# One-core two-block network: first mixer's banks, state-space states in pairs, and the order of work at the stage borders

### What does this kernel compute?

```python
def first_block(x, mem, positions, ...):           # once
    h = rmsnorm(x, norm_mix_g)
    c_q, c_kv, k_r, u_ssm, x_q, gate_logits = split_combined(h @ w_in)
    y_a = mla_branch(c_q, c_kv, k_r, ...) @ w_o_mla
    y_b = s5_branch(u_ssm, ...) @ w_o_ssm
    y_c = cross_branch(x_q, mem, ...) @ w_o_cross
    gates = sigmoid(gate_logits + b_gate)
    x = x + (gates[0] * y_a + gates[1] * y_b + gates[2] * y_c) @ w_out
    g_ff, v_ff = split(causal_dwconv(rmsnorm(x, norm_ffn_g) @ w_up, conv_w, conv_b))   # 2 x 2816 channels, 3 taps
    return x + (silu(g_ff) * v_ff) @ w_down

def s5_branch(u, ...):                             # 32 groups of 16 channels, 64 complex states each
    bu_re, bu_im = einsum('blgc,gnc->blgn', u, bb_re), einsum('blgc,gnc->blgn', u, bb_im)
    s_re, s_im = associative_scan(_ssm_combine, (a_re, a_im, bu_re, bu_im), axis=1)
    y = einsum('blgn,gcn->blgc', s_re, c_re) - einsum('blgn,gcn->blgc', s_im, c_im) + d_skip * u
    y = gelu(y)
    return y * sigmoid(y @ w_glu + b_glu)

def second_block(x, ...):
    for l in range(2):
        x = x + 0.5 * ((silu(h @ w1) * (h @ w3)) @ w2)          # h = rmsnorm(x), 2816 channels
        q_sb, k_sb, v_sb, q_r, k_r, v_r, g_r, u_p, gate = split(rmsnorm(x) @ w_in[l])
        y_sb, y_ret, y_pool = stick_breaking_attention(q_sb, k_sb, v_sb), retention(q_r, k_r, v_r, g_r), pool_mixer(u_p)
        x = x + (sigmoid(gate[0]) * (y_sb @ w_branch_sb) + sigmoid(gate[1]) * (y_ret @ w_branch_ret)
                 + sigmoid(gate[2]) * (y_pool @ w_branch_pool)) @ w_out
        x = x + 0.5 * ((silu(h @ w1) * (h @ w3)) @ w2)          # h = rmsnorm(x)
    return rmsnorm(x, g_final)
```

### What does the change do?

Five edits. (1) The state tiles 4 to 15 go through TensorE in pairs, every second unit; the second of a pair goes to the last bank of `big`, the two matmuls of equal kind stand next to each other, and four state buffers take the place of two. (2) In the first mixer a quarter of the key-value product gets a bank of its own (`kvx`). (3) In the second block's mixers the retention values, with a moving side of 512, come first, and the stick-breaking values later; the turning of half t = 0 is put in two parts around the last step of half t = 1, also at the borders into feed-forwards. (4) In the feed-forwards the first pair of products is evacuated in an order of its own; at the mixers' gates ScalarE splits the next unit before the gate. (5) At the border behind the convolving feed-forward the first unit of the next stage gets its low part by transfer, two products change places, and one split moves behind the squares of the norm.

```diff
@@ -56,7 +56,7 @@
 U_MIX1, U_FFN, U_MIX2 = 37, 3 * NI, 30
 U_BLOCK1 = U_MIX1 + U_FFN
 U_LAYER = U_FFN + U_MIX2 + U_FFN
-LO_BY_DMA = range(7, 31)
+LO_BY_DMA = [*range(7, 31), U_BLOCK1]
...
-          ["c0"], ["c1"], ["c2"], ["gc0"], ["kv"], ["qb"], ["qa"], ["gc1"], ["gc2"], ["gc3"], ["bc0", "bc1"],
+          ["c0"], ["c1"], ["c2"], ["gc0"], ["kv", "kvx"], ["qb"], ["qa"], ["gc1"], ["gc2"], ["gc3"], ["bc0", "bc1"],
...
+UNITS2 = [["rvu0"], ["rv0"], ["sbq"], ["sbk"], ["rq"], ["rk"], ["sbv"], ["up"], ["rgu0", "rgu1"],
           ["rg0", "rg1"], ["ga0"], ["ga1"], ["ga2"], ["ga3"], ["ba0", "ba1", "ba2", "ba3"], ["gp0"], ["gp1"],
           ["gp2"], ["gp3"], ["bp0", "bp1", "bp2", "bp3"], ["gr0"], ["gr1"], ["gr2"], ["gr3"], ["br0", "br1"],
           ["br2", "br3"], ["wou0"], ["wou1"], ["wou2"], ["wo"]]
+
+
+S5_IN, S5_OUT = {}, {}
+for _j in range(4):
+    S5_IN[7 + _j], S5_OUT[9 + _j] = [_j], [_j]
+for _j in range(4, ST, 2):
+    S5_IN[7 + _j], S5_OUT[10 + _j] = [_j, _j + 1], [_j, _j + 1]
 
 
 def make_plan():
...
@@ -209,7 +216,11 @@
         turn[0] = 0
         norm("f1", l)
         ffn("f1", l, 0, ("m", l))
-        norm("m", l)
+        for c in (0, 1):
+            small(f"mT{c}", None, l)
+        part("rv1", l)
+        for c in (2, 3):
+            small(f"mT{c}", None, l)
         for u in range(U_MIX2):
             for j in UNITS2[u]:
...
@@ -671,17 +686,16 @@
                 pe.wait_ge(S(f"xs_t1{'ab'[half]}"), n)
                 turn(1, range(4 * half, 4 * half + 4), lambda j: big[:, 2 + half, (j % 4) * P:(j % 4 + 1) * P], 4)
 
-            def turn_0(n):
+            def turn_0(n, half):
 
                 def bank_of(j):
                     return big[:, j // 2, (j % 2) * P:(j % 2 + 1) * P]
 
-                pe.wait_ge(S("xs_t0a"), n)
-                turn(0, range(KD // 2), bank_of, 2)
-
-                pe.wait_ge(S("xs_t0b"), n)
-                pe.wait_ge(S("h_lo"), splits(n) + KD)
-                turn(0, range(KD // 2, KD), bank_of, 2)
+                pe.wait_ge(S(f"xs_t0{'ab'[half]}"), n)
+                if half == 1:
+
+                    pe.wait_ge(S("h_lo"), splits(n) + KD)
+                turn(0, range(4 * half, 4 * half + 4), bank_of, 2)
 
             def fm(k, l, out, moving, K, m, n=None):
 
...
@@ -715,19 +729,33 @@
                                    kk == 0, kk == KD - 1)
                     fin(last)
 
-            def tm_unit(k, l, name, n=None):
+            def tm_unit(k, l, name):
 
                 unit_in(k, l)
                 place_free(pe, name, l)
                 for t in (1, 0):
-                    if n is not None and t == 0:
-                        turn_0(n)
                     for kk in range(KD):
-                        if n is not None:
-                            pe.wait_ge(S("h_lo"), splits(n) + ((1 - t) * KD + kk + 1))
                         last = mm3(bank(name, l)[:, t * TOK:(t + 1) * TOK], hk(kk, t * P, P), w(k, l, kk * TOK, TOK),
                                    kk == 0, kk == KD - 1)
                 fin(last)
+
+            def tm_first(k, l, names, n):
+
+                for t in (1, 0):
+                    place_free(pe, names[t], l)
+                    for kk in range(KD):
+                        if kk % 4 == 0:
+                            unit_in(k + kk // 4, l)
+                        if (t, kk) == (1, KD - 1):
+                            turn_0(n, 0)
+                        pe.wait_ge(S("h_lo"), splits(n) + ((1 - t) * KD + kk + 1))
+                        last = mm3(bank(names[t], l)[:, :], hk(kk, t * P, P), w(k + kk // 4, l, (kk % 4) * 512, 512),
+                                   kk == 0, kk == KD - 1)
+                        if (t, kk) == (0, 3):
+                            fin(last)
+                    fin(last)
+                    if t == 1:
+                        turn_0(n, 1)
 
             def branch(k, l, names, moving, K):
 
...
@@ -860,10 +890,13 @@
                 down_in(k1 + 5, NI - 2)
                 down_part(k1 + 5, 1, 0, 1)
                 down_part(k1 + 5, 1, 1, 1)
+                if l is None:
+                    down_part(k1 + 5, 0, 0, 1)
                 down_in(k1 + 6, NI - 1)
                 fin(down_part(k1 + 6, 1, 0, 2, stop=True))
                 fin(down_part(k1 + 6, 1, 1, 2, stop=True))
-                down_part(k1 + 5, 0, 0, 1)
+                if l is not None:
+                    down_part(k1 + 5, 0, 0, 1)
                 fin(down_part(k1 + 5, 0, 1, 1))
                 down_part(k1 + 6, 0, 0, 2, parts=(0,))
                 if after is not None:
...
@@ -894,28 +927,35 @@
                                             bbd[:, a, 4 * b:4 * b + 4, :].rearrange("p j c -> p (j c)"), ident)
                 fin(last)
 
-            def s5_in(j):
-
-                if j % 8 == 0:
-                    place_read(pe, "ux0" if j == 0 else "ux1")
+            def s5_in(js):
+
+                if js[0] in (0, 8):
+                    place_read(pe, f"ux{js[0] // 8}")
                     place_read(pe, "bT")
-                place_free(pe, f"bu{j}")
-                b, q = j // 4, 32 * (j % 4)
+                if js[0] == 4:
+                    place_read(pe, "xp")
+                for j in js:
+                    place_free(pe, f"bu{j}")
                 for a in range(2):
-                    last = pe.matmul(pb["p3"][:, a * TOK:(a + 1) * TOK], Bl[a][q:q + 32, b, :],
-                                     u_fm[q:q + 32, b, :], start=True, stop=True, tile_position=(q, 0))
-                fin(last)
-
-            def s5_out(j):
-
-                b, q = j // 4, 32 * (j % 4)
-                if j % 4 == 0:
-                    place_free(pe, f"cy{j + 3}")
-                pe.wait_ge(S("s_ready"), j + 1)
-                out = pb["p2"][q:q + 32, (b % 2) * TOK:(b % 2 + 1) * TOK]
-                s = s5_pq[j % 2]
-                pe.matmul(out, Cl[0][:, j, :], s[:, 0:TOK], start=True, stop=False)
-                fin(pe.matmul(out, Cl[1][:, j, :], s[:, TOK:2 * TOK], start=False, stop=True))
+                    for j in js:
+                        b, q = j // 4, 32 * (j % 4)
+                        last = pe.matmul(bu_bank(j)[:, a * TOK:(a + 1) * TOK], Bl[a][q:q + 32, b, :],
+                                         u_fm[q:q + 32, b, :], start=True, stop=True, tile_position=(q, 0))
+                        if a == 1:
+                            fin(last)
+
+            def s5_out(js):
+
+                if js[0] % 4 == 0:
+                    place_free(pe, f"cy{js[0] + 3}")
+                pe.wait_ge(S("s_ready"), js[-1] + 1)
+                for a in range(2):
+                    for j in js:
+                        b, q = j // 4, 32 * (j % 4)
+                        last = pe.matmul(pb["p2"][q:q + 32, (b % 2) * TOK:(b % 2 + 1) * TOK], Cl[a][:, j, :],
+                                         s5_s[j % 4][:, a * TOK:(a + 1) * TOK], start=a == 0, stop=a == 1)
+                        if a == 1:
+                            fin(last)
 
             def x_kT():
 
...
@@ -1072,9 +1114,13 @@
                     place_free(pe, "kv")
                     for part in range(2):
                         for t in range(T):
+                            if (part, t) == (1, 1):
+                                fin(last)
+                                place_free(pe, "kvx")
                             for kk in range(2):
-                                last = mm3(big[:, 2 * part + t, :], bk(3 + kk, t * P, P),
-                                           w(u, None, kk * D + part * 512, 512), kk == 0, kk == 1)
+                                out = bank("kvx")[:, :] if (part, t) == (1, 1) else big[:, 2 * part + t, :]
+                                last = mm3(out, bk(3 + kk, t * P, P), w(u, None, kk * D + part * 512, 512),
+                                           kk == 0, kk == 1)
                     fin(last)
                 elif u == 14:
                     unit_in(u)
...
@@ -1143,10 +1189,10 @@
                     m_probs(1)
                 if u == 30:
                     m_out(1)
-                if 7 <= u < 7 + ST:
-                    s5_in(u - 7)
-                if 9 <= u < 9 + ST:
-                    s5_out(u - 9)
+                if u in S5_IN:
+                    s5_in(S5_IN[u])
+                if u in S5_OUT:
+                    s5_out(S5_OUT[u])
             ffn(U_MIX1, None, "f0", 2, 3)
 
 
...
@@ -1369,14 +1415,34 @@
                         up_copy(par, done)
                         ffn_silu(par, used, s1 + (f + 1))
 
-                for i in range(NI):
-                    k = k0 + (0 if i == 0 else 3 * i - 1 if i < NI - 1 else 3 * i - 2)
+                def first_pair():
+
+                    used = [plan.unit_done(k0 + par, l) for par in range(2)]
+                    if conv:
+                        up_copy(0, used[0])
+                        conv_first(0, 0, ua)
+                        up_copy(1, used[1])
+                        split_act(act, k0, l)
```

(115 more changed lines are left out.)

12 lines of the change are left out of this document (4 added, 8 removed).

### What did one profiled run look like?

One profiled execution on the slowest core, in us unless ns is written; L12 is line 12 of the kernel. 1 busy time (PEld: TensorE's weight loads), 2 busy tenths in 40 slices (PEclk: granted clock), 3 DMA queues, 4 the chain that ended last, 5 costly groups with the idle time before them and its releaser, 6 DMA issues.

```text
span 1616.4 us, 23914 instructions
## 1 busy us (share of the span) xinstructions
PE 1586.5 (98%) x9746; PEld 1408.0 (87%) x9746; DVE 1093.8 (68%) x1403; ACT 865.6 (54%) x998; POOL 73.4 (5%) x64
## 2 busy tenths in 40 slices
PE   8999999999999999999999999999999999999998
PEld 6977899888878888889998888888888899988886
DVE  7769848788787666654566666676666545666665
ACT  7877574666565444554355444554445543454443
POOL 1112000000000000011100000000000101000000
PEclk9999999999999999999999999999999999999999
DMA  7999986454545555443454655455554434546451
GB/s 289 277 248 255 282 222 208 167 221 175 194 179 189 200 185 185 175 169 125 160 205 159 213 183 200 159 205 188 183 195 170 177 119 165 209 157 222 182 191 75
DMA packets 44117, 309.65 MB, mean 192 GB/s; under 512 B 4976, under 2 KB 5360, under 8 KB 7280
## 3 DMA queue, kind: packets, MB, share of 16 engines
q1 hardware_dynamic: 39696, 279.87, 48.0%
q0 software_dynamic: 3456, 25.17, 7.6%
q10 hardware_dynamic: 864, 3.15, 0.5%
HBM read 307.12 MB, written 1.05 MB: 191 GB/s over the span
## 4 chain that ended last, share of the span: by engine, by line
PE 88%; DVE 7%; ACT 2%; issue 1%; DMA 1%; SPq 0%; POOL 0%; POOLq 0%; ACTq 0%; DVEq 0%
PE pairs L791 21%; PE pairs L798 11%; PE pairs L615 9%; PE pairs L616 9%; PE pairs L617 9%; PE big L615 7%; PE big L617 7%; PE big L616 7%; DVE wlo L546 3%; PE pairs L810 1%; DVE ar L1714 1%; ACT whi L532 1%; DVE ar L1722 1%; PE pairs L905 1%; ACT h_both L1294 1%
## 5 line engine op out<-in xcount | busy, mean ns | idle before, releaser
L546 DVE TENSOR_TENSOR wlo<-raw,whi 128x2048 fp32r<-128x2048 f32 x236 | 540.3, 2299 | 246.5 <-ACT whi L532 244.3
L532 ACT ACTIVATE whi<-raw 128x2048 fp32r<-128x2048 f32 x260 | 494.2, 1910 | 84.8 <-PE big L617 71.3
L791 PE MATMUL pairs<-h_both,whi 128*128 128x512 f32 x1600 | 408.2, 392 | 2.4 <-DVE ar L1714 2.4
L791 PEld LDWEIGHTS pairs<-h_both,whi 128*128 128x128 f32 x1600 | 290.4, 189 | 55.7 <-issue 2.0
L615 PE MATMUL pairs<-h_both,whi 128*128 128x256 f32 (+1 forms) x816 | 234.8, 288 | 0.0
L798 PEld LDWEIGHTS pairs<-h_both,wlo 128*128 128x128 f32 x1600 | 218.2, 190 | 15.7
L616 PE MATMUL pairs<-h_both,whi 128*128 128x256 f32 (+1 forms) x816 | 230.8, 283 | 0.0
L617 PE MATMUL pairs<-h_both,wlo 128*128 128x256 f32 (+1 forms) x816 | 230.7, 283 | 0.0
L1294 ACT ACTIVATE ar<-pairs 128x512 f32<-128x512 f32 x133 | 79.2, 596 | 277.0 <-PE pairs L791 224.1
L798 PE MATMUL pairs<-h_both,wlo 128*128 128x256 f32 x1600 | 223.0, 282 | 0.0
L615 PE MATMUL big<-whi,b_hi 128*128 128x512 f32 x454 | 178.3, 393 | 2.7 <-DVE wlo L546 1.4
(11 more groups left out here) (242 smaller groups left out, 1948.3 us busy)
## 6 DMA issues: line engine op xcount, KB each, us to landing
raw<-weights SPq DMA_DIRECT2D x262, 1024.0 KB, 4.8
wlo<-weights POOLq DMA_DIRECT2D x24, 1024.0 KB, 13.4
ar<-consts ACTq DMA_DIRECT2D x1, 2112.0 KB, 11.7
ar<-mem SPq DMA_DIRECT2D x2, 512.0 KB, 5.6
raw<-weights SPq DMA_DIRECT2D x4, 256.0 KB, 6.1
x_rows<-x SPq DMA_DIRECT2D x1, 1024.0 KB, 11.2
out<-ar SPq DMA_DIRECT2D x2, 512.0 KB, 2.7
ar<-ssm_bc SPq DMA_DIRECT2D x1, 512.0 KB, 14.5
```

The lines of the kernel that those rows point to most:

```text
L532: act.activation(whi[:, slot(u), :], raw[:, u % RING, :], ACT.Copy).then_inc(S("hi_done"), 1)
L546: dve.tensor_tensor(wlo[:, slot(u), :], raw[:, u % RING, :], whi[:, slot(u), :].bitcast(F32), ALU.subtract)\
L791: return pe.matmul(out, w(k, l, (half * KD + kk) * P, P)[0], h_both[:, kk, :, :].rearrange("p a t -> p (a t)"), start=kk == 0, stop=kk == ...
```

### What were the times without the change?

| what | value |
|---|---|
| median of 3 runs | 1616.79 us |
| profiled execution, time and span | 1618.19 us, 1616.4 us |
| TensorE matmul busy | 1586.5 us (98%) |
| VectorE busy | 1093.8 us (68%) |
| ScalarE busy | 865.6 us (54%) |
| DMA, mean over the span | 192 GB/s |
| mean granted TensorE clock | 0.998 |

### What was predicted before the run?

The prediction took TensorE, busy 98% of the span, to bound the kernel nearly everywhere. Pairs 10 us, less 2 us for transfers and VectorE, plus 3.5 us at borders gave about 12 us saved: 1605 us, range 1600 to 1611.

### Did it help?

The kernel now needs 1.1% less time.

The changed kernel takes 1599.53 us (median of 4 runs, 1599.42 to 1600.01) beside 1616.59 us for the kernel before: a ratio of 0.9889, 95% interval 0.9877 to 0.9901. The profiled execution took 1599.49 us, with a span of 1597.7 us; the profiled execution before lay 1.6 us above its median, so the two traces differ by 18.7 us.

What follows compares the result with a forecast made beforehand.

Steps and rivals of the forecast that it cites:

- the borders: Stage borders and evacuations: the new orders touch perhaps half of waits of 4.3, 2.4 and 1.7 us, saving 3 to 4 us.
- The three rows: Waits of TensorE at the borders and the evacuations, 4.3, 2.4 and 1.7 us, perhaps half of them touched.
- the prediction's own opening: Whole kernel: TensorE is busy 98% of the span; its waits on other engines total little more than ten microseconds behind the start.
- the pairs overlap: First mixer, state-space pairs: neighbours' matmuls on different rows overlap, saving 9 to about 12 us; 10 taken.
- the score product: Later mixer: sixteen instructions on alternating row halves take 1.7 us, not 2.6 one after another, so matmuls on different rows overlap.
- The lower bound: First mixer: pairs overlapping only as far as the scores do save about a third of 12 x 2.04, 9 us.
- what takes it back: Around 180 us: DMA share 1.04, VectorE busy 18.8 of 20 us; shorter units leave little room, 2 us off.
- The rival: Six units: no overlap, and TensorE waits about 1 us each for VectorE or a low part; 1623 us, chance 0.04 slower.

### Why was the prediction wrong in its size?

**What made the kernel faster.** The kernel is 17.1 us faster (1616.59 to 1599.53) because TensorE, which bounds it, hardly waits at the stage borders any more: from the end of the first mixer on its listed waits fell from 12.1 to 1.6 us, and it gained 12.7 us over that stretch in the traces. The rest comes from the pairs of state tiles in the first mixer: with the tiles sent one by one again and all else kept, the kernel took 1605.3 us, 5.8 us more by the medians and 4.6 us more in the traces. The two terms add up to 17.3 to 18.5 us, as the first mixer does not take the same time in every execution; the profiled execution before, 1.6 us above its median, ran part of that mixer, from 159 to 163 us, at half clock.

**Step that failed: the borders.** The prediction added three waits, 4.3, 2.4 and 1.7 us, and took the new orders to touch perhaps half, 3 to 4 us. They closed nearly all: 12.7 us. Three things were wrong in that term. The three rows were not the whole list: rows of 2.2, 1.4, 1.3 and 0.9 us stood in it as well, and the prediction's own opening had put the waits at little more than ten microseconds. Of the 4.3 us, 2.1 lay in the first mixer and at no border. And half was a guess, where each row's line and place could have been held against the diff: the five waits of 0.4 us stand behind the turning that the change halves, the two of 1.1 us at the branch products whose unit ScalarE now splits ahead of the gate, the six up to 0.7 us behind the first pair of products in a feed-forward. The runs show each: with the first pair's order put back 1604.9 us, 4.7 us of it behind the first pairs in the trace; with the split behind the gate again 1602.3 us, 1.37 us in each mixer; with the turning in one piece 1602.6 us, 2.4 us of it at the five borders. The remaining 3.9 us, 2.0 at the mixers' entries and 1.9 at the end of the convolving feed-forward, were read from the traces alone; no run took those edits away.

**Right in mechanism: the pairs overlap.** The prediction read from the score product that matmuls on different rows overlap, gave 9 to 12 us and took 10. The overlap is whole: both tiles of a pair start 0.01 us apart, and a pair takes the 2.05 us of one tile, which frees six times that, 12.3 us, on TensorE. The lower bound was loosely worked out. Its 0.22 us an instruction is not what the trace shows, where the eight instructions of one tile take 2.04 us, 0.26 us each; at that price the scores, eight instructions of 256 columns and eight of 128, would take 3.1 us one after another, and the 1.7 us that they take save nearer a half than a third. And a third of 12 x 2.04 us is 8 us, not 9.

**Mis-sized: what takes it back.** The prediction took 2 us off, as transfers and VectorE had little room, and so 8 us net. The net was 5.8 us by the medians of the run with single tiles, so some 6.5 us were given back. The traces show where. At 142 us the changed kernel was 3.8 us ahead of the one with single tiles. TensorE then came to unit 18 (a block of weights) early, found its low part not there, stood 3.2 us and ran the next stretch at half the clock; at 154 us the changed kernel was 1.3 us behind, and its whole net gain comes after that. The low part was late because GpSimd, whose queue sends it, waited for VectorE's mean square of the queries. That was the place, not the cause: with the transfer sent 7.3 us earlier the kernel took 1600.5 us, as the wait in front of unit 18 was gone but, 13 us behind that unit's start, one of 4.9 us for VectorE stood in its place, at a product that starts at 158.0 us there and at 158.2 us in the changed kernel. VectorE was busy 75.9 of the 80 us from 120 to 200 us before the change and 75.25 after it. With 1.5 us of VectorE's work per tile left out the kernel took 1597.4 us, that product started at 153.2 us, and TensorE waited for transfers, at a DMA share of 1.03. So both that the prediction named as full are limits, VectorE first and the transfers 2 us behind; only the price was too low.

**The two errors together.** Against the sum 10 - 2 + 3.5 = 11.5 us (forecast as about 12) stand 5.8 us by the run with single tiles and 12.7 us by the traces. The pairs were taken 2 us too high, the borders 9 us too low, so the first error hid part of the second. The time fell out of the range, by 0.5 us, since the range left no room for borders that close almost wholly.

**The rival.** The way to a slower kernel was that pairs do not overlap and make TensorE wait for VectorE or a low part. The waits came, in six places between 120 and 195 us and for 7.5 us in all; the overlap, which it denied, paid for them.

**What stays open.** In the three runs that leave the first mixer as the change made it, that mixer took 0.3 to 1.0 us longer in its profiled execution than in the changed kernel's. Whether this is its spread, or a shift that the other edits bring, was not tried. The second key-value bank, which the pairs need, was not taken away alone.

### What carries over to other kernels?

When an engine is 98% busy, the listed waits are nearly the whole room of a change in order (here 10.5 us of them went behind the first mixer, and 12.7 us were won): add all the rows of the stretch that the change touches, and hold each row's line and place against the diff, instead of taking a share of the largest. A matmul saved on the bounding engine is worth its time only as far as the others have room in that same stretch; with VectorE at 94 to 95% over 80 us and the transfers close behind it, about half of what the pairs freed came back as waits and half clock. A wait that ends at one queue can be the place and not the cause: remove it alone, and see whether another turns up further on.

### What did the runs show of the hardware that was not expected?

- Two matmuls with 32 columns of weights each, into different partitions of one bank (`128*32`, all 128 rows), also run side by side: eight instructions in 0.99 us, where four took 0.98 us in the kernel before (131.99 to 132.97 us).
- With the pairs TensorE stood idle for 3.2 us in front of unit 18, from 144.9 to 148.1 us, with 0.99 us of waiting a little ahead of it; the granted clock was 0.50 from 146 to 152 us and 0.78 to 154 us. The Trainium skill, "TensorE: Matmul & The Clock Gate", Part 1, has the same two levels, 1.2 and 2.4 GHz, set by how busy the engine has been; the trace agrees, with 9 to 11 matmuls in 2 us at 0.50 and 19 in the 2 us from 154 us on. A wait's length alone did not settle it: one of 2.1 us in the kernel before was followed by a granted clock of 0.50 from 160 to 162 us, and one of 2.3 us at the same product, with the single tiles, left it at 1.00.
- Of the 14 executions of the kernel before that were taken beside the experiments, the seven with a mean granted clock of 0.999 took 1615.97 to 1616.80 us, and the seven with 0.997 or 0.998 took 1617.51 to 1618.16 us.
- The accumulating transfers of 1024 KB took 13.4 us (median of 24) from issue to landing before and 14.6 us (median of 25) after. The plain loads of the same size took 4.8 us, as a median over the whole span, in both.
